# Another distribution of the first two blocks' query and front slots over turns 0 to 7

### What is the reference?

```python
q = (xt @ w_q).reshape(T, PEER_HEADS, 2, HALF)
sc = jnp.einsum('thpd,hpnd->thpn', q, sub_keys)
s_top, i_top = lax.top_k(sc, PEER_TOPK)               # 8 heads x 2 halves: 16 top lists
cand = s_top[:, :, 0, :, None] + s_top[:, :, 1, None, :]
best, pos = lax.top_k(cand, PEER_TOPK)                # 16 experts of a head
...
hu = jnp.einsum('tkd,td->tk', peer_u[ic], xc)         # gathered rows, 128 of a token
act = jax.nn.gelu(hu, approximate=False) * gc
return jnp.einsum('tk,tkd->td', act, peer_v[ic])
```

### What does the change do?

Block 0's remaining 31 front slots are spread evenly over the 32 rows of turns 0 and 1 (15 in turn 0, 16 in turn 1). Block 1's front begins with turn 2, and takes four slots per three rows until it ends; blocks 2 and later are as before.

```diff
--- before.py
+++ after.py
@@ -918,6 +918,8 @@
         SCORE_SLOTS = [QUERY_AT + QUERIES_OVER * j // (HP - 1) for j in range(HP)]
         FRONT_END = SCORE_SLOTS[-1] + TOP_LAG + 1
         assert FRONT_END <= (H - 1) * TOPK + TOPK - 4
+        REST_TURNS, FIRST_FRONT = 2, (4, 3)
+        assert (H * TOPK - 4 - REST_TURNS * TOPK) * FIRST_FRONT[0] >= FRONT_END * FIRST_FRONT[1]
         assert SCORE_SLOTS[1] + TOP_LAG < 6 * TOPK and SCORE_SLOTS[3] + TOP_LAG < 7 * TOPK
 
         def queries(f, back=0):
@@ -950,8 +952,9 @@
             if rows_of(nb) == NS:
                 f = NORM + (n - 1) * TOPK + s
                 return [f] if n >= 1 and f < FRONT_END else []
-            if isinstance(turn, int) and turn == 1:
-                return [2 * s, 2 * s + 1]
+            if isinstance(nb, int) and nb == 1:
+                slot = (n - REST_TURNS) * TOPK + s
+                return list(range(slot * FIRST_FRONT[0] // FIRST_FRONT[1], (slot + 1) * FIRST_FRONT[0] // FIRST_FRONT[1])) if slot >= 0 else []
             return [n * TOPK + s]
 
         def over_turns(eng, a_turn, finish):
@@ -1002,8 +1005,8 @@
 
         def front_rest(slot, s):
 
-            left = FRONT_END - HEAD_SCORED[1]
-            for i in range(s * left // TOPK, (s + 1) * left // TOPK):
+            left, slots = FRONT_END - HEAD_SCORED[1], REST_TURNS * TOPK
+            for i in range(s * left // slots, (s + 1) * left // slots):
                 slot(0, HEAD_SCORED[1] + i)
 
         def chunk_slot(nb, f):
@@ -1445,8 +1448,8 @@
                         sample_state(nb)
                     for f in front_steps(turn, n, nb, s):
                         front_slot(nb, f)
-                    if isinstance(turn, int) and turn == 0:
-                        front_rest(front_slot, s)
+                    if isinstance(turn, int) and turn < REST_TURNS:
+                        front_rest(front_slot, turn * TOPK + s)
                 if not dots_left:
 
                     pe.wait_ge(front_dve.sem, front_dve.value(TBLOCKS, f"top{HP - 1}"))
```

### Where does the old version spend its time?

One profiled execution on the slowest core, in us unless ns is written; L12 is line 12 of the kernel. 1 busy time (PEld: TensorE's weight loads), 2 busy tenths in 40 slices (PEclk: granted clock), 3 DMA queues, 4 the chain that ended last, 5 costly groups with the idle time before them and its releaser, 6 DMA issues.

```text
span 3491.8 us, 52952 instructions
## 1 busy us (share of the span) xinstructions
PE 3198.0 (92%) x17651; PEld 1692.9 (48%) x17651; DVE 2406.0 (69%) x5831; ACT 854.4 (24%) x2031; POOL 2115.6 (61%) x2229
## 2 busy tenths in 40 slices
PE   4998998599999999999999999999999999989977
PEld 2665665454544454445444544454445454534422
DVE  5564324767767777777677767776777777877884
ACT  1322111023222322232222222322232223222221
POOL 0012910366677767766677667666776677776665
PEclk9999999899999999999999999999999999999999
DMA  4345132699999999999999999999999999999998
GB/s 156 109 115 153 49 127 74 209 355 387 409 408 394 395 408 408 395 393 408 405 390 392 408 408 394 398 409 399 394 395 408 404 399 388 408 408 363 408 374 313
DMA packets 381789, 1188.71 MB, mean 340 GB/s; under 512 B 49299, under 2 KB 96791, under 8 KB 381393
## 3 DMA queue, kind: packets, MB, share of 16 engines
q0 software_dynamic: 302112, 1099.09, 80.8%
q1 hardware_dynamic: 77680, 84.07, 7.3%
q10 hardware_dynamic: 1728, 2.16, 0.2%
HBM read 1161.67 MB, written 31.94 MB: 342 GB/s over the span
## 4 chain that ended last, share of the span: by engine, by line
PE 47%; DVE 15%; DMA 12%; issue 10%; POOL 5%; DVEq 1%; SPq 0%; ACT 0%; POOLq 0%
PE ep_ps L1437 30%; DMA rings<-in_peer_v_dram,idx 8%; PE front_ps L1305 8%; DVE rings L1816 4%; PE front_ps L1356 4%; DMA rings<-in_peer_u_dram,idx 3%; POOL rings L734 3%; PE ep_ps L322 2%; POOL w_o L1213 2%; PE front_ps L1374 2%; DVE top_places L1725 1%; DVE top_places L1728 1%; DVE others L1726 1%; DVE top_val L1727 1%; POOL w_o L1220 1%
## 5 line engine op out<-in xcount | busy, mean ns | idle before, releaser
L1437 PE MATMUL ep_ps<-rings,diag 128*128 128x512 f32 x4096 | 1993.9, 614 | 137.7 <-DMA rings<-in_peer_v_dram,idx 120.7
L734 POOL DMA_INDIRECT rings<-in_peer_u_dram,idx x1024 | 977.7, 955 | 665.1 <-issue 397.1
L1816 DVE CUSTOM_DVE_ANT_0 rings<-rings,x_ps 128x1024 f32<-128x1024 f32 x1024 | 1238.4, 1212 | 77.1 <-DMA rings<-in_peer_u_dram,idx 74.0
L734 POOL DMA_INDIRECT rings<-in_peer_v_dram,idx x1024 | 991.0, 968 | 368.4 <-issue 265.7
L1437 PEld LDWEIGHTS ep_ps<-rings,diag 128*128 128x128 f32 x4096 | 716.6, 191 | 911.6 <-issue 589.0
L1554 ACT ACTIVATE diag<-ident,act_v 128x128 f32<-128x128 f32 x1024 | 379.1, 393 | 557.7 <-PE ep_ps L1437 557.6
L1374 PEld LDWEIGHTS front_ps<-h1T,wq_ring 128*128 128x128 f32 x1728 | 216.2, 198 | 48.0 <-issue 48.0
L1374 PE MATMUL front_ps<-h1T,wq_ring 128*128 128x128 f32 (+1 forms) x1728 | 216.3, 278 | 1.2 <-issue 1.2
L492 PE MATMUL job_ps<-rings,w_ring 128*128 128x352 f32 (+2 forms) x672 | 208.6, 473 | 7.9 <-DMA w_ring<-in_w_in_dram 4.0
L1534 ACT ACTIVATE q_T<-front_ps 128x128 f32<-128x128 f32 (+1 forms) x144 | 38.3, 266 | 671.5 <-PE front_ps L1374 671.5
L322 PE MATMUL ep_ps<-rings 128*128 128x352 f32 x576 | 198.8, 480 | 3.1 <-DMA rings<-in_w_in_dram 3.1
(11 more groups left out here) (350 smaller groups left out, 3074.1 us busy)
## 6 DMA issues: line engine op xcount, KB each, us to landing
wq_ring<-scratch_wq_tiles SPq DMA_DIRECT2D x44, 512.0 KB, 7.3
rings<-in_peer_u_dram,idx POOLq DMA_INDIRECT x1024
rings<-in_peer_v_dram,idx POOLq DMA_INDIRECT x1024
ops<-scratch_op_blocks SPq DMA_DIRECT2D x35, 256.0 KB, 8.9
scratch_wq_tiles<-in_w_q_dram SPq DMA_DIRECT2D x16, 512.0 KB, 5.2
w_ring<-in_w_in_dram SPq DMA_DIRECT2D x12, 512.0 KB, 4.0
rings<-in_w_in_dram SPq DMA_DIRECT2D x12, 512.0 KB, 7.5
xrow<-in_x_prompt_dram SPq DMA_DIRECT2D x8, 512.0 KB, 3.7
```

What stands on the lines that cost most here:

```text
L734: return pool.indirect_dma_start(out=ring, out_offset=None, in_=table, in_offset=bass.IndirectOffsetOnAxis(ap=index, axis=0))
L1437: mm = pe.matmul(out_ps[:, half, :], diag[:, s % DIAGS, :], v[:, row % RING, half * 512:(half + 1) * 512], start=head == 0 and s == 0, sto ...
L1816: dve.tensor_tensor_reduce(u[:, row % RING, :], u[:, row % RING, :], x, 1.0, 0.0, ALU.mult, ALU.add, hu[:, par, s:s + 1]).then_inc(dots, 1)
```

### How long did it take before?

| | us |
|---|---|
| median of 3 runs | 3496.35 (3495.09 to 3497.05) |
| the profiled execution | 3493.52 |
| its span | 3491.8 |
| PE busy | 3198.0 (92%) |
| DVE busy | 2406.0 (69%) |
| ACT busy | 854.4 (24%) |
| POOL busy | 2115.6 (61%) |

### Did it help?

Run time stayed within half a per cent, down by 0.22%.

The changed kernel takes 3485.78 us (median of 10), the kernel before 3494.53 us (median of 10 on the same chip). The ratio is 0.9978 with a 95% interval of 0.9969 to 0.9986: 0.22% faster. The two profiled executions took 3484.02 and 3493.52 us, with spans of 3482.3 and 3491.8 us, 9.5 us apart. One of the ten executions of the changed kernel took 8597.11 us, unlike all others; it is left out of the ratio, and the median of the other nine is 3485.69 us.

The account below looks back on a forecast made before the run. VectorE was taken to bound the kernel where the change acts: minus 17 us (turn 0) and 5 (turn 1), about 22 won, 12 given back in turns 2 to 7, so minus 10 us: 3486 us, range 3473 to 3496.

Parts of the forecast that it names:

- Turn 0: First turn, VectorE-bound at 62.9 us: six of twelve lists leave at 2.8 us each, minus 17 us, 46 us left.
- Turn 1: Second turn, 52.8 us before: six lists replace 32 products; 48 us expected with coupling of the engines, minus 5 us.
- The give-back of the lists: Turns 2 to 7: block 1's 16 lists within 28.5 rows, VectorE 3.1 us a row, about 8 us lost.
- The give-back of the products: Turns 2 to 7: product slots cost PE 2.63 us a row, with small waits perhaps 4 us over 43 rows.
- The gain stayed to the end: Later blocks: they run at the gathers' pace, so the whole gain of 10 us stays to the end.
- The feared other side: Turns 2 to 7: compressed front starves gathers, 3.3 us a row over 43 product rows, 30 us; near 3505 us; slower 0.08.

### Why was the prediction right, and where its steps were not?

The prediction was 3486 us, a gain of 10 us made of 22 won in turns 0 and 1 and 12 given back in turns 2 to 7. The time was 3485.78 us. The main cause of the outcome is that VectorE set the length of turn 0, and that six of its twelve top lists went to a turn in which they cost less than they saved: with them turns 1 and 2 took 82.3 us, without them 80.1, and turn 0 is 17.2 us shorter. The number that shows it: with all twelve lists put back into turn 0, and the rest of the change kept, the kernel took 3497.43 us, 11.7 us more, and no longer differed from the kernel before (ratio 1.0007, 0.9997 to 1.0017).

**Turn 0: right.** It was said that a list costs 2.8 us of VectorE and that six fewer take 17 us off, as the gathers are far from their limit there (197 GB/s, against 408 in steady stretches). Turn 0 fell from 61.60 to 44.43 us, 17.2 us.

**Turn 1: the size was off.** 48 us were expected, 5 less than the 52.75 before; it took 41.38, 11.4 less. The 48 came from VectorE's 43, TensorE's 46 and the gathers' 46 us, with something added for coupling. VectorE's sum alone set the turn: its waits in it are all behind its own operations, none over 0.4 us. The two others were taken too high, because the weighted sums and the v gathers may lag behind the dots. TensorE stood 5.5 us for v gathers, was busy for 34.7 us, and ran some 13 of 16 rows of the weighted sum and 4 queries (53 and 64 matmuls recorded). Of the bytes, 14.4 MB moved (349 GB/s over 41.38 us), all of them gathers, 31 issued, where 16.8 MB had been counted; the 5 us for query tiles have nothing behind them in this turn, as the last loads of query tiles had been issued before turn 0 and the next were issued in turn 5. With all twelve lists in turn 0 and none in turn 1 the lag was longer still: 34.4 us for turn 1 and 45.7 for turn 2.

**The give-back of the lists: right in mechanism and in size.** With 16 lists over 28.5 rows VectorE was said to need 3.1 us a row, for 8 us in all. Turn 6 took 50.60 us, 3.16 a row. The stretch of queries and lists took 114.2 us for 42 rows before and 95.7 us for 31.5 rows now; above 2.57 us a row, the gathers' pace, that is 6.3 and 14.7 us, 8.4 more. TensorE was busy 49.7 of turn 6's 50.6 us and looked like a rival. It was not the limit: with half of the query matmuls of this block left out, the turn stayed at 50.64 us; with half of the operations of its lists left out, it fell to 47.64, where the chain of waits is 99% TensorE. So VectorE sets it, and TensorE stands 3 us behind, with the gathers (408 GB/s then) close by. For that reason, because turn 5 did not move, and because turn 8 grew by 2.7 us, leaving out half of each list brought 7.4 us, 2.4 of them an earlier start of turn 0, and not the 10 to 13 expected of that run.

**The give-back of the products: the size was off by half.** 4 us were expected over 43 rows at 2.63 us on TensorE and small waits. 43.5 rows took 120.0 us, 8.2 above the gathers' pace; the 26 rows of before took 67.2, 0.4 above it. A row was 2.76 us. In turn 3 the chain of waits is wholly TensorE's, rows 68.1% and products 32.1% of 45 us: the products cost 0.90 us a row there and not the 0.72 that had been reckoned.

**The mix was left out of the sum: the step that failed.** The prediction counted product rows and list rows and no cost for the slots between. The eight mix steps cost TensorE 1.72 us each, as much as a row. Packed at four slots per three rows, the stretch of norm and mix took 52.9 us for 16.5 rows (3.21 a row) against 61.9 us for 22 rows (2.82) before. Above the gathers' pace that is 10.5 and 5.4 us: 5.1 more. Two things are in it. While the mix steps run, TensorE is busy without a gap: 25.8 us for eight steps and seven rows now, 31.2 us for eight steps and ten rows before, which is 7.8 and 5.5 us above the gathers' pace, 2.3 of the 5.1. Behind them the layer norm runs over VectorE, and TensorE waits 3.8 us for it (3.6 before). No run leaves out one of the two, so that how they share the rest stays open. Together they are why turn 5 took 50.7 us, and why it stayed at 50.7 us with half of each list's operations left out and at 50.3 with half of each query's matmuls left out. With block 1's schedule shifted so that the mix fell into turn 4, turn 4 took 52.3 us.

**The ledger.** Won: 28.5, not 22. Given back in turns 2 to 7: 7.8 (products) + 5.1 (mix) + 8.4 (lists) - 0.4 (rows behind the front) = 21, not 12. "Mix" stands for the whole stretch of norm and mix. Then 4.0 us came back in turn 8, which the prediction did not have. It was at full rate in both kernels: 16.6 MB now (407 GB/s over 40.77 us) and 18.3 MB before (408 over 44.74). At most part of this can be that the slower turns 2 to 7 let the gathers catch up: by the start of turn 8 the same 133 u and 116 v gathers had been issued in both, and since the start of turn 0 130.2 MB had moved now and 129.6 before, 0.7 MB or 1.6 us. In turn 8 itself 33 gathers were issued now and 36 before; why, no run shows. The total agrees with the forecast because the surplus of 6.5 us in turns 0 and 1 and the 4 us in turn 8 cover the 9 us that were missing from the give-back; the close number is partly luck. The gain stayed to the end as was said: turns 9 to 15 took 302.28 and 302.05 us.

**The feared other side** was that block 1's products cost 3.3 us a row over 43 rows, as in turn 1 of the kernel before, and the kernel ends at 3505 us. With the products at two slots a row a pace near this does appear (91.4 us for 29 rows, 3.15 a row); at four slots per three rows it does not (2.76).

### What carries over to other kernels?

Work that rides beside a bandwidth-bound stream is free only while its density keeps each engine's sum per row under the stream's pace, so take it from the stretch where an engine already sets the pace and the stream idles (here turn 0), and check the density where it lands. When a schedule is compressed by a factor, sum every kind of slot in it, not the two that one thinks of: a kind that costs as much as a row (the mix) can lie in the slowest stretch of all (3.21 us a row). An engine that is busy 98% of a stretch (TensorE in turn 6) need not be its limit; taking work away from each candidate in turn tells which is, and how close the next one stands.

### What did the runs show of the hardware?

A short VectorE operation that the next one waits for costs some 0.15 us more than its own duration. In the changed kernel's turn 6, the first maximum of a top list lasts 0.30 us, and the operation that waits for it starts 0.45 us after it; the next operations of the list start 0.44 to 0.51 us apart. The pick's maximum and the dot product behind it, which does not wait for it, start 0.35 us apart though the first lasts 0.43. DVE in order of time:

```profile
908.64 0.30 DVE L1727 MAX8 top_val<-front_ps 128x8 f32<-128x128 f32 x1
909.09 0.09 DVE L1728 MATCH_VALUE_LOAD top_places<-top_val,front_ps 128x8 f32 x1
...
911.70 0.43 DVE L678 MAX8 head_best<-ep_sums 128x8 f32<-128x256 f32 x1 [0.26 <-DVE top_idx L1732]
912.05 1.20 DVE L1819 CUSTOM_DVE_ANT_0 rings<-rings,x_ps 128x1024 f32<-128x1024 f32 x1
```

Six such operations make a list hold the engine for some 2.8 us (six lists fewer made turn 0 shorter by 17.2 us). The Trainium skill, page "VectorE: DVE Perf Modes", section "The DRAIN you can't avoid", has a chain of copies take the same time with a semaphore after each as with one at the end; the rows here differ from that, with 0.15 us between end and next start behind a wait and an overlap of 0.08 us without one; they are other operations than the page's copies.

The gathers run at 408 GB/s from HBM in the steady stretches, in a program on one core. The Trainium skill, "HBM Reference", section "Specifications (TRN2)", states some 425 GB/s for a core that streams alone and 358 with its partner active; the 408 GB/s of the trace are nearer to the first.
